# Moving the low parts of the attention weights from GpSimd to VectorE, and the split of the turned queries ahead of the gate's passes

## The edit

All low parts of the attention's weight pieces, from the keys of head 2 on, become VectorE's; GpSimd keeps those before. VectorE computes them at four places of each pair of heads (`low_before`): ahead of the low parts of an even head's first values, at the even head's end, at the odd head's start, and behind the low part of the turned queries. At each it takes all pieces whose buffer's former user comes before the product named. The gate's copy (`a_gate`) is parted from its two scaling passes (`a_gate_scaled`), which on VectorE now come behind the low part of the queries and the low parts of weights; on ScalarE the queries' high part comes ahead of the gate's sigmoid. At the last head ScalarE runs the softmax's exponentials ahead of a weight's high part.

```diff
--- before.py
+++ after.py
@@ -121,6 +121,8 @@
 SPLIT_PIECES = [piece for piece in LOADS if piece[0] not in UNSPLIT]
 BY_VECTOR = [piece for piece in SPLIT_PIECES
              if piece[0] in ("mq", "mv", "xc") or piece in (("mk", 0, 0), ("mk", 1, 0), ("ak", 0, 0), ("wa", PAIRS - 1, 1))]
+HEADS = SPLIT_PIECES[SPLIT_PIECES.index(("ak", 2, 0)):]
+BY_VECTOR = [piece for piece in SPLIT_PIECES if piece in BY_VECTOR or piece in HEADS]
 BY_GPSIMD = [piece for piece in SPLIT_PIECES if piece not in BY_VECTOR]
 MORE_SPLIT = 2
 IN_KEYS_PLACE = (("xc", 0, 0), ("xc", 0, 1))
@@ -1006,6 +1008,19 @@
                             v = low(parts_of(piece)[:, 1], load_of(piece)[0][:], parts_of(piece)[:, 0])
                         v.then_inc(w_low_vector, 1)
 
+            turn_low = [0]
+
+            def low_before(name):
+
+                while turn_low[0] < len(HEADS):
+                    piece = HEADS[turn_low[0]]
+                    user = before_in_buffer(SPLIT_PIECES.index(piece))
+                    if user is not None and ORDER.index(user) >= ORDER.index(name):
+                        return
+                    dve.wait_ge(w_high, SPLIT_PIECES.index(piece) + 1)
+                    low(parts_of(piece)[:, 1], load_of(piece)[0][:], parts_of(piece)[:, 0]).then_inc(w_low_vector, 1)
+                    turn_low[0] += 1
+
             def cells(t):
                 return t.rearrange("p (r m t) -> p r m t", r=2, m=MH)
 
@@ -1432,6 +1447,8 @@
                 if j > 0:
                     dve.wait_ge(az_v.sem, az_v.after("prod", j - 1))
                 dve.tensor_copy(azz[:], ring(("az", j), 0, COLS)).then_inc(az_v.sem, 1)
+
+            def a_gate_scaled(j):
                 dve.wait_ge(az_v.sem, az_v.after("z", j))
                 dve.tensor_scalar(azw[:], azz[:], -1.0, LARGEST, ALU.mult, ALU.min).then_inc(az_v.sem, 1)
                 dve.wait_ge(az_v.sem, az_v.after("clamp", j))
@@ -1558,6 +1575,7 @@
                     if h == 0:
                         ka_turn(1)
                     ka_low(h + 1)
+                    low_before(("av", h))
                     a_values_low(h)
                     if j > 0:
                         output_low(j - 1)
@@ -1569,11 +1587,14 @@
                     a_values_low(h + 1)
                     if j == 0:
                         a_gate(0)
+                        a_gate_scaled(0)
                         a_gate_product(0)
                     else:
                         branch_add(j - 1)
+                    low_before(("wa", j - 1) if j > 0 else ("az", 0))
                     gated(h)
                 elif h < AH - 1:
+                    low_before(("aq", j + 1))
                     ka_copy(h + 1)
                     pt_low(h)
                     a_query(j + 1)
@@ -1582,6 +1603,8 @@
                     ka_copy(h + 2)
                     a_gate(j + 1)
                     a_query_low(j + 1)
+                    low_before(("qt", j + 1))
+                    a_gate_scaled(j + 1)
                     ka_turn(h + 2)
                     gated(h)
                     a_gate_product(j + 1)
@@ -1589,7 +1612,7 @@
                     merge_bias(1)
                     pt_low(h)
                     merge_bias(2)
-                    low_part(("wa", j))
+                    low_before(("gb", 1))
                     gated(h)
                     add_gated(2, slice(0, 3 * COLS), False)
                     merge_bias(3)
@@ -1972,13 +1995,13 @@
                     split_before(("az", j + 1))
                     gather(h + 2)
                     split_before(("qt", j + 1))
+                    a_query_high(j + 1)
                     a_gate(j + 1)
-                    a_query_high(j + 1)
                     give_back(h + 2)
                     head_rstd(h)
                 else:
+                    softmax_exp(h)
                     split_before(("gb", 1))
-                    softmax_exp(h)
                     merge_sigmoid(0)
                     split_before(("gb", 2))
                     merge_sigmoid(1)
```

## What the kernel has to compute

```python
proj = xn @ w_in                       # aq, ak, av, az and the merge gate g are column ranges of it
aq = _rope_partial(a_q.reshape(B, S, A_HEADS, 2, A_HEAD_DIM).transpose(0, 2, 3, 1, 4))
ak = _rope_partial(a_k.reshape(B, S, A_HEADS, 2, A_HEAD_DIM).transpose(0, 2, 3, 1, 4))
av = a_v.reshape(B, S, A_HEADS, A_V_DIM).transpose(0, 2, 1, 3)
...
s = jnp.einsum('bhcqd,bhckd->bhcqk', qblk, k).astype(jnp.float32) * scale
p = jax.nn.softmax(s, axis=-1)
a = p[:, :, 0] - lam * p[:, :, 1]
return jnp.einsum('bhqk,bhke->bhqe', a, v.astype(jnp.float32))
...
o = _rmsnorm(o, a_norm_g).astype(jnp.float32) * (1.0 - lam_init)
h_b = o * jax.nn.silu(a_z)
y = g_a * (h_a @ w_branch_m) + g_b * (h_b @ w_branch_a)
```

## The kernel as it stood

| what | value |
|---|---|
| time, median of 3 runs | 525.44 us |
| the profiled execution's time / its span | 523.9 us / 522.2 us |
| TensorE (PE) busy | 499.8 us, 96% of the span |
| VectorE (DVE) busy | 276.3 us, 53% |
| ScalarE (ACT) busy | 197.8 us, 38% |
| GpSimd (POOL) busy | 61.0 us, 12%, of it 59.3 us in 24 low parts of weights |
| granted TensorE clock, 302.2 to 310.2 us | 0.76 |
| granted TensorE clock, 324.3 to 338.6 us | 1.00 |
| first scores of heads 2, 4 and 6, by the chain that ended last | begin 307.24, 376.66, 444.85 us; take 2.93, 1.78, 1.72 us |
| value product of the odd head behind them (h = 3, 5, 7) | begins 324.32, 392.59, 460.78 us |

### Profiler output for the unedited kernel

How to read it: one execution, slowest core, us unless ns; L and a number is a source line. 1 busy time by engine, 2 the same in 40 slices (tenths; PEclk the granted TensorE clock), 3 DMA queues, 4 the chain that set the end, 5 groups by cost and what they waited for, 6 DMA issues and landing times.

```text
span 522.2 us, 6857 instructions; the slowest of 8 cores (518.1 to 522.2 us)
## 1 busy us (share of the span) xinstructions
PE 499.8 (96%) x2770; PEld 428.1 (82%) x2770; DVE 276.3 (53%) x479; ACT 197.8 (38%) x328; POOL 61.0 (12%) x31
## 2 busy tenths in 40 slices
PE   6999999999999999999999979999899998999985
PEld 3379888888888888788988869988699887898864
DVE  5787898978755433424434355243652534544632
ACT  4872154435564412123523324230442504324421
POOL 0000020100000001024002130140500505001000
PEclk9999999999999999999999979999989999899999
DMA  7964041529883425384030370015440123706941
GB/s 212 323 253 122 0 159 43 201 83 287 274 284 96 146 98 201 105 276 138 11 116 16 132 260 3 1 41 140 110 154 1 42 67 113 223 1 151 306 148 40
DMA packets 27439, 70.23 MB, mean 135 GB/s; under 512 B 2960, under 2 KB 11920, under 8 KB 27408
## 3 DMA queue, kind: packets, MB, share of 16 engines
q1 hardware_dynamic: 21504, 65.76, 38.9%
q10 hardware_dynamic: 5904, 4.04, 3.1%
HBM read 67.17 MB, written 0.52 MB: 130 GB/s over the span
## 4 chain that ended last, share of the span: by engine, by line
PE 92%; DVE 5%; ACT 2%; issue 1%; DVEq 0%; ACTq 0%
PE ps L630 57%; PE ps L638 21%; PE ps L887 3%; PE ps L899 1%; PE ps L909 1%; PE ps L680 1%; PE ps L694 1%; PE ps L661 1%; DVE a_gate_work L1436 1%; PE ps L672 1%; DVE a_gate_z L1438 1%; PE ps L755 1%; PE ps L774 1%; ACT x_split L1649 1%; DVE x_split L1046 0%
## 5 line engine op out<-in xcount | busy, mean ns | idle before, releaser
L630 PE MATMUL ps<-x_split,w_split 128*128 128x512 f32 x576 | 134.7, 392 | 0.0
L630 PEld LDWEIGHTS ps<-x_split,w_split 128*128 128x128 f32 x576 | 107.6, 188 | 23.4 <-issue 1.1
L600 POOL TENSOR_TENSOR w_split<-w_raw,w_split 128x1024 fp32r<-128x1024 f32 x24 | 59.3, 2487 | 386.3 <-ACT w_split L1649 386.3
L630 PEld LDWEIGHTS ps<-w_split,x_split 128*128 128x128 f32 x768 | 96.7, 200 | 1.9 <-issue 1.9
L630 PE MATMUL ps<-w_split,x_split 128*128 128x256 f32 x768 | 98.2, 291 | 0.0
L638 PE MATMUL ps<-w_raw,x_own_f 128*128 128x256 f32 x352 | 78.8, 379 | 0.5 <-DVE k_f L1388 0.5
L638 PEld LDWEIGHTS ps<-w_raw,x_own_f 128*128 128x128 f32 x352 | 66.2, 190 | 10.3 <-issue 1.1
L630 PE MATMUL ps<-pT_m,w_split 128*128 128x512 f32 x192 | 45.5, 397 | 0.0
L630 PEld LDWEIGHTS ps<-pT_m,w_split 128*128 128x128 f32 x192 | 36.0, 188 | 8.5
L1649 ACT ACTIVATE w_split<-w_raw 128x1024 fp32r<-128x1024 f32 x32 | 32.5, 1049 | 23.8 <-DMA w_raw<-pieces 22.0
L1453 DVE SCALAR_TENSOR_TENSOR v_split<-ps,rstd_columns,v_split 128x256 fp32r<-128x256 f32 x32 | 13.9, 478 | 41.8 <-ACT v_split L1649 41.8
(11 more groups left out here) (252 smaller groups left out, 639.9 us busy)
## 6 DMA issues: line engine op xcount, KB each, us to landing
w_raw<-pieces SPq DMA_DIRECT2D x90, 512.0 KB, 6.4
late_raw<-pieces SPq DMA_DIRECT2D x12, 512.0 KB, 14.1
x_tiles<-xT SPq DMA_DIRECT2D x8, 512.0 KB, 10.3
branch_raw<-pieces SPq DMA_DIRECT2D x8, 512.0 KB, 4.8
turn_in<-k_f ACTq DMA_DIRECT2D x16, 64.0 KB, 2.1
k_f<-turn_in ACTq DMA_DIRECT2D x16, 64.0 KB, 5.3
x_own_raw<-xoT SPq DMA_DIRECT2D x1, 528.0 KB, 16.5
order_mask<-consts SPq DMA_DIRECT2D x1, 512.0 KB, 19.1
```

Of the source, the lines that this page charges most:

```text
L600: pool.tensor_tensor(parts_of(piece)[:, 1], load_of(piece)[0][:], parts_of(piece)[:, 0].bitcast(F32), ALU.subtract).then_inc(w_low_pool, 1)
L630: mm = pe.matmul(dst, st(a, k), mv(b, k), start=(start and k == 0 and n == 0), stop=(stop and k == count - 1 and n == len(PASSES) - 1))
```

## Forecast, written ahead of the run

TensorE was taken to bound the attention part; 6.7 us of removed waits plus 1 us for the first pair's slow scores, less 2.6 us of new waits, gave 5.1 us net and 520.2 us, range 517.0 to 523.3.

## Measured

Change in run time: -1.2%.

The changed kernel took 520.15 us (median of 6 runs) against 527.12 us for the kernel before on the same chips; the ratio is 0.9875, with a 95% interval of 0.984 to 0.9909. That is 1.25% faster, some 6.6 us. One of the six runs took 586.15 us, with four cores at a granted clock of 0.81 to 0.85; the ratio leaves it out, and without it the median is 519.20 us. The profiled execution took 519.12 us, its slowest core's span was 517.4 us.

The account below looks back on a forecast made before the run.

Parts of the forecast that it names:

- The removed wait: Before a new pair's first scores: TensorE's three waits for the turned queries' low part, 6.7 us, all go.
- The clock: First pair's scores, 2.93 us against 1.78 us in the second: 1 us of gain added for that.
- The new waits: Next value product, waiting for the values' low parts: 0.9 us in the second pair, 1.7 us in the third.
- no such wait in the first pair: First pair: TensorE would not wait anew for the values' low parts ahead of the next value product.
- The turn of the keys: On VectorE, behind three weight parts of 1.22 us and the gate: it would end some 1.1 us later.
- the landing of the returned keys: Releases ScalarE's split of the keys; would come later with the turn, delaying the low parts of keys and values.
- The cost of the moved low parts: Three weight parts at 1.22 us on VectorE ahead of gate and key's turn; 2.6 us of the gain comes back.
- The other three places: One or two weight passes of 1.22 us at each, with 0.9 us or more left before TensorE needs them.

## Review

### Why the prediction was right, and which terms were mis-sized

The forecast was 520.2 us, a gain of 5.1 us: 6.7 us of removed waits, 1 us for a clock that had fallen, less 2.6 us of new waits (525.44 less 5.1 is 520.3 us). The time was 520.15 us, the gain 1.25%, about 6.6 us. That the time was hit so closely is luck in part: the gain was 1.5 us larger than forecast, and the kernel before was 1.7 us slower in this comparison.

**The main cause: TensorE no longer stands still ahead of the first scores of a pair, and so keeps its clock.** On the slowest core it waited there 6.7 us in three waits for the turned queries' low part. The order of the queries alone, with all low parts left on GpSimd, took the kernel from 525.81 to 517.21 us (ratio 0.9832); the low parts on VectorE alone took it only to 524.04 us (0.9965). So the reordering is what made the kernel faster.

**The removed wait: right.** It was forecast that both parts of the queries, 0.4 us each, would fit under the head's output product. None of the wait is left. Its size holds for the slowest core only: the seven others waited 4.2 to 6.4 us before, and the mean of the eight is 5.5 us.

**The clock: the mechanism was seen, the term mis-sized.** 1 us was added for the first pair's scores (2.93 us at a granted clock of 0.50). On the slowest core the scores of three pairs took 6.43 us in all before and 4.98 us after, and the value products behind them 39.44 us before and 35.34 us after: 5.5 us and not 1 us. In the mean of the eight cores it is 2.8 us (43.2 against 40.3 us). The forecast looked at the scores and not at the product behind them, which ran at 0.88. That this was the clock, and the clock was due to standing still, was shown by filling the wait with matmuls that nobody reads: the waiting chain stayed as long, the products fell from 13.1 us to 11.8 us each, and the kernel from 525.81 to 521.92 us. Before, the clock fell on some cores and on others not, and the metric takes the slowest.

**The terms together.** Over the three turns from one pair to the next, each taken from the query transposes to the second value product, the mean of the cores fell from 59.44 to 54.23 us, or by 5.2 us: 5.5 us of removed waits and 2.8 us of clock, less 2.6 us of new waits, which is 0.5 us more than the turns show. The slowest cores of the two profiles differ by 8.3 us there (63.33 and 55.06 us), but their spans by only 4.8 us (522.2 and 517.4 us); they are two different cores, so the terms of the slowest core must not be added up to the kernel's gain.

**The new waits: right in kind, wrong in place and in one mechanism.** Forecast were none in the first pair, 0.9 us in the second and 1.7 us in the third; measured were 1.5, 0.9 and 1.0 us on the slowest core, 3.4 us in all, and 2.2 to 3.3 us on the seven others, 2.6 us in the mean of the eight. The sum was met in the mean, but "no such wait in the first pair" failed. The turn of the keys was to end 1.1 us later, counted from the gate's copy; it ended 0.3 to 0.5 us later. And the landing of the returned keys was to decide in the second and third pair; it decided in the first, clearly not in the second, and in the third by 0.1 us. ScalarE's split of the keys, in order of time in the changed kernel:

```profile
320.93 1.06 ACT L1672 ACTIVATE kT_a<-k_f 128x1024 fp32r<-128x1024 f32 x1 [1.18 <-DMA k_f<-turn_in]
...
386.63 1.06 ACT L1672 ACTIVATE kT_a<-k_f 128x1024 fp32r<-128x1024 f32 x1 [0.69 <-DMA k_f<-turn_in]
...
452.47 1.06 ACT L1672 ACTIVATE kT_a<-k_f 128x1024 fp32r<-128x1024 f32 x1 [0.81 <-DMA k_f<-turn_in]
```

In the first pair it began 15.3 us behind the gate's copy (305.64 us), before 13.7 us, and VectorE waited 0.5 us for it. In the second pair it began only 0.13 us later than before (386.50 us), while VectorE was in the softmax until 387.71 us and took the keys' low part at 387.73 us: there VectorE's own order ended last, by way of the later head's output. In the third pair the split began 14.8 us behind the gate's copy (437.70 to 452.47 us), before 15.7 us (440.17 to 455.82 us). What had been forecast as 1.1 us later was 0.9 us earlier there. So the place of the split moved by +1.6 to -0.9 us between the two profiles, more than the 0.3 to 0.5 us by which the turn was delayed; why these transfers take longer one time than another was not tested.

**The cost of the moved low parts: forecast as a give-back, and it is one.** Their 3.49 us stand ahead of the gate and the key's turn. With the same three parts behind the turn of the keys and nothing else changed, the waits were gone and the kernel took 516.72 us (511.5 us as a mean over the eight cores; the order alone had 512.4 us). By the times of the slowest core alone, the order without the moved parts (0.9832, interval 0.9789 to 0.9876) and the whole change (0.9875, interval 0.984 to 0.9909) overlap. The mean over the eight cores tells them apart: 511.8 to 513.0 us in the four executions of the one, 514.5 to 515.5 us in the five of the other that the ratio counts, and 51.76 against 54.23 us in the three turns. So moving the parts to this place took back about 2.5 us of what the order had gained.

**The other three places: right.** They were forecast to have room for the moved weight parts. At the end of an even head two parts, 2.35 us, delayed the head's output by 1.3 us, and no wait of TensorE appeared there.

**GpSimd's hold on VectorE: real, but not what decided.** The gate's second pass has both inputs in SBUF and took 2.46 us beside GpSimd and 0.43 us without it; the queries' low part, with one input in PSUM, took 0.41 and 0.42 us. The Trainium skill, "SBUF — State Buffer", section "Who interferes with whom", says that a VectorE instruction with two SBUF inputs contends with a GpSimd instruction that reads SBUF, and calls the port pair that they share an exclusive lock. These durations agree: a GpSimd part lasts 2.4 us, and the gate's second pass ended 0.3 us behind GpSimd's three parts (376.27 and 375.99 us). With the queries ahead of those passes, their length no longer mattered to TensorE's scores; it still mattered to the turn of the keys behind them, and with the order alone TensorE waited 0.7 to 2.5 us on three of the eight cores for the values' low parts.

### What to carry to other kernels

When the bounding engine waits a few times for 2 us, look at the granted clock of the stretches behind the wait, on all cores: the lost clock can cost as much as the wait. Put first, on each helping engine, what the bounding engine needs next; then new work on such an engine belongs where it would idle, and not merely behind the one thing that was late. Before moving work off an idle-looking engine because it slows another, try the order alone: here it gave more than the whole change (517.21 against 525.81 us), and the move took some of it back until its parts stood where VectorE would have idled.

### What was not expected of the hardware

The same kind of stop, behind 1.8 us of short matmuls, lowered the clock in some turns and not in others of one execution. Of the 24 turns before (three on each of eight cores), 13 show slow scores or a slow product behind them, after stops of 1.66 to 2.49 us; the 11 others had stops of 1.06 to 2.35 us and kept 11.8 us for the product. With the low parts alone moved, a stop of 1.13 us and one of 0.92 us around the transposes of the probabilities were followed by a product of 13.22 us on one core; on two other cores stops of 1.10 or 1.33 us and of 0.92 us were followed by one of 11.74 or 11.75 us. So the length of the stop alone does not decide. Whether its place in time does was not tested.
